# Router stretch with sixteen slab slots, interleaved first gathers and unread products; last combine moved ahead of the overflow branch

## What was changed

- The ring of slab slots has 16 slots in place of 14; the new ones lie where the norm's weight row, squares and router weights were, and open once both tiles of `h2` and the split router weights are there.
- Tile 0 of the second norm is completed before tile 1's residual sum on VectorE, and TensorE turns `h2` tile by tile into four banks in place of two, and multiplies by the router weights tile by tile.
- `keep_going(n)` issues n products of 512 columns into `pa` that nothing reads, at four places of the stretch.
- ScalarE copies the router product before it rounds `h2` for the gathers.
- The rank sums take operands of type float32r. The one-hots come before the gates on VectorE.
- The first gathers are interleaved with the slab products of the first expert; the turning of the gates and of the first one-hot stand before its last gate-and-up slab, and its next-group gathers behind that slab.
- The last combine stands ahead of the overflow branch; inside the branch's experts, the combine stands at their end. VectorE reads the branch's value before the experts.

```diff
-SLOTS = 14
+SLOTS = 16
-ROUTE, WROUTER, BDOWN, BRAW = 5632, 6656, 9216, 10240
+ROUTE, WROUTER, BDOWN, BRAW = 6144, 5120, 9216, 10240
...
-        slots += [freed[:, RING * part + q, :, :] for q in LAST for part in range(2)] + [w(H2, 2048, 4)]
+        slots += [freed[:, RING * part + q, :, :] for q in LAST for part in range(2)] + [w(LN2, 2048, 4), w(LN2 + 2048, 2048, 4), w(H2, 2048, 4)]
...
+                elif at in (SLOTS - 3, SLOTS - 2):
+                    sp.wait_ge(h2_ready, NT)
+                    sp.wait_ge(small_split, 2)
...
-            pe.wait_ge(h2_ready, 2)
+            def keep_going(count):
+
+                for _ in range(count):
+                    pe.matmul(pa[:, :], ones[:, :].bitcast(F32R), small[:, :, :].rearrange("p k n -> p (k n)"), start=True, stop=True)
+
             h2 = w(H2, 2048, NT)
-            turns_of_tokens(TURNS["h2"], lambda t, k: h2[:, t, P * k:P * (k + 1)], 4)
-            pe.wait_ge(turn_lo, 12 + 2 * G)
             pe.wait_ge(small_split, 2)
-            narrow_product(oT)
+            for r in range(4):
+                t, q = divmod(r, 2)
+                if q == 0:
+                    if t == 1:
+                        keep_going(10)
+                    pe.wait_ge(h2_ready, t + 1)
+                for m in range(4):
+                    mm = pe.transpose(h2_bank[r][:, P * m:P * (m + 1)], h2[:, t, P * (4 * q + m):P * (4 * q + m + 1)], ident[:, :])
+                mm.then_inc(turn_out, 1)
+            for t in range(NT):
+                pe.wait_ge(turn_lo, 8 + 2 * G + 2 * (t + 1))
+                for part in range(2):
+                    for k in range(KD):
+                        mm = pe.matmul(pb[0:64, P * t:P * (t + 1)], small[:, k, :], oT[part][:, k, P * t:P * (t + 1)],
+                                       start=part == 0 and k == 0, stop=part == 1 and k == KD - 1)
+            mm.then_inc(narrow_t_out, 1)
+            keep_going(2)
             narrow_back(1)
 
+            every = ones[:, :].bitcast(F32R)
+            keep_going(11)
             pe.wait_ge(chosen, 1)
...
             mm.then_inc(rank_out, 1)
+            keep_going(6)
...
-                for s in range(3):
+                for s in range(KD):
+                    if first:
+                        first_blocks(range(s + 2, min(s + 3, KD)))
+                        first_rows_in(s)
+                    if s == KD - 1 and first:
+                        turn_gates()
+                    if s == (KD - 1 if first else 3):
+                        turn_one_hot()
                     slab(s)
...
-            first_gather()
-            turn_gates()
+            first_blocks((0, 1))
             for e in range(EXPERTS):
                 expert(*divmod(e, TURNED), 0, e == 0)
+            for t in range(NT):
+                combine(EXPERTS // TURNED, 0, t)
             n_over = pe.value_load(over_i[0:1, 0:1], min_val=0, max_val=OVER // TURNED)
...
-            for t in range(NT):
-                combine(n_over + EXPERTS // TURNED, 0, t)
...
+            narrow_turned(2)
             for t in range(NT):
                 act.wait_ge(h2_ready, t + 1)
                 act.activation(h2s[0][:, t, :], w(H2, 2048, NT)[:, t, :], ACT.Copy).then_inc(h2_hi, 1)
-            narrow_turned(2)
...
-            dve.wait_ge(ln2_in, 16)
-            norm(resid, 16, w(LN2, D), w(H2, 2048, NT), h2_ready, 7)
+                if t == 0:
+                    dve.wait_ge(ln2_in, 16)
+                norm(resid, 16, w(LN2, D), w(H2, 2048, NT), h2_ready, 7, (t,))
```

More of the change, by code:

```diff
@@ L189, in decoder_layer @@
         over_values = over_mixer("over_values", work_at, 4608, [P, OVER], F32)
+        m_sel = over_mixer("m_sel", work_at, ROUTE, [P, NT, EXPERTS])
+        strict = over_mixer("strict", work_at, ROUTE + 512, [P, P])
         b_gu = over_mixer("b_gu", work_at, 7168, [P, D])
@@ L378, in silu_z_of @@
             return a.rearrange("p (t n) -> p t n", t=NT) if g < 2 else a
+        h2_bank = [pt[:, 0, :], pt[:, 1, :], pu[:, 0, :], pu[:, 1, :]]
         pt_all = pt[:, :, :].rearrange("p a n -> p (a n)")
@@ L884, in _ @@
+            keep_going(11)
             pe.wait_ge(chosen, 1)
[L885 to L889, removed]
+            pe.matmul(pb[:, 64:96], strict[:, :], m_sel[:, 0, :], start=True, stop=True)
+            pe.matmul(pb[:, 96:128], strict[:, :], m_sel[:, 1, :], start=True, stop=False)
@@ L890, in _ @@
+            pe.matmul(pb[:, 96:128], every, m_sel[:, 0, :], start=False, stop=True)
             for t in range(NT):
-                mm = pe.matmul(pb[:, 128:160], ones[:, :], m_sel[:, t, :], start=t == 0, stop=t == NT - 1)
+                mm = pe.matmul(pb[:, 128:160], every, m_sel[:, t, :], start=t == 0, stop=t == NT - 1)
             mm.then_inc(rank_out, 1)
+            keep_going(6)
             def gather(c, buf, dst):
@@ L900, in gather, with first_blocks @@
                 return mm
-            def first_gather():
-                for c in range(KD):
+            def first_blocks(blocks):
+                for c in blocks:
                     if c >= 2:
@@ L906, in first_gather, with first_rows_in, turn_gates @@
                     gather(c, 0, (pb, pa)[c % 2][:, 0:T]).then_inc(first_out[c % 2], 1)
+            def first_rows_in(c):
+                pe.wait_ge(first_read[c % 2], c // 2 + 1)
+            def turn_gates():
                 for q in range(2):
                     pe.wait_ge(first_read[q], KD // 2)
+                pe.wait_ge(gates_split, 1)
+                for t in range(NT):
+                    mm = pe.transpose(pa[:, P * t:P * (t + 1)], gate4[:, t, :, :].rearrange("p a e -> p (a e)").bitcast(F32), ident[:, :])
+                mm.then_inc(weights_t, 1)
             def open_accumulators(t):
@@ L1004, in expert, with into_tokens @@
                 opening(1)
-                for s in range(3):
-                    slab(s)
[L1007 to L1012, removed]
-                gather_next(1)
-                open_accumulators(0) if first else combine(i, j, 0)
+                for s in range(KD):
[6 more added lines that the diff above has]
+                        turn_one_hot()
+                    slab(s)
+                    if s == 5 and not first:
+                        gather_next(0)
+                if first:
+                    gather_next(0)
+                gather_next(1)
+                def into_tokens(t):
+                    if first:
+                        open_accumulators(t)
+                    elif not shift:
+                        combine(i, j, t)
+                into_tokens(0)
                 turn_act(0)
-                open_accumulators(1) if first else combine(i, j, 1)
+                into_tokens(1)
                 pe.wait_ge(gather_read, i * (2 * TURNED) + (2 * j + 2 + KD + KD * shift))
@@ L1024, in expert @@
                 down_slab(11)
-            def turn_gates():
-                pe.wait_ge(gates_split, 1)
-                for t in range(NT):
-                    mm = pe.transpose(pa[:, P * t:P * (t + 1)], gate4[:, t, :, :].rearrange("p a e -> p (a e)").bitcast(F32), ident[:, :])
-                mm.then_inc(weights_t, 1)
+                if shift:
+                    for t in range(NT):
+                        combine(i, j + 1, t)
             pe.wait_ge(bias_split, 2)
@@ L1299, in _ @@
             for r in range(4):
-                turned(TURNS["h2"] + r, oT[0][:, 2 * r:2 * r + 2, :], 2)
+                t, q = divmod(r, 2)
+                act.wait_ge(turn_out, TURNS["h2"] + r + 1)
+                act.activation(oT[0][:, 4 * q:4 * q + 4, P * t:P * (t + 1)], h2_bank[r].rearrange("p (a b) -> p a b", a=4),
+                               ACT.Copy).then_inc(turn_hi, 1)
+            narrow_turned(2)
             for t in range(NT):
@@ L1405, in turned_lo, with norm @@
                 dve.tensor_tensor(dst, pt[:, n % 2, :].rearrange("p (a b) -> p a b", a=2), hi_part, ALU.subtract).then_inc(turn_lo, 1)
-            def norm(src, st, weight, dst, ready, roots):
-                for t in range(NT):
+            def norm(src, st, weight, dst, ready, roots, tiles=range(NT)):
+                for t in tiles:
                     dve.wait_ge(root, roots + t)
@@ L1712, in _ @@
                 dve.tensor_tensor(v, pu[:, bank_of(n) + t, :], v, ALU.add).then_inc(x2_ready, 1)
-            dve.wait_ge(ln2_in, 16)
-            norm(resid, 16, w(LN2, D), w(H2, 2048, NT), h2_ready, 7)
+                if t == 0:
+                    dve.wait_ge(ln2_in, 16)
+                norm(resid, 16, w(LN2, D), w(H2, 2048, NT), h2_ready, 7, (t,))
             for r in range(4):
-                turned_lo(TURNS["h2"] + r, oT[1][:, 2 * r:2 * r + 2, :], oT[0][:, 2 * r:2 * r + 2, :])
+                t, q = divmod(r, 2)
+                dve.wait_ge(turn_hi, TURNS["h2"] + r + 1)
+                place = (slice(None), slice(4 * q, 4 * q + 4), slice(P * t, P * (t + 1)))
```

(38 more changed lines are left out.)

## What the kernel has to compute

```python
h2 = rms_norm(x, ln2_w[layer]).reshape(b * l, d)          # (256, 1024)
x = x + moe_ffn(h2, ...)

def moe_ffn(h, w_router, b_router, w_gate_up, b_gate_up, w_down, b_down):
    logits = jnp.matmul(h, w_router) + b_router           # (256, 32)
    top_vals, top_idx = lax.top_k(logits, TOP_K)          # TOP_K = 4
    gates = jax.nn.softmax(top_vals, axis=-1)
    ...
    def expert_block(args):
        xblk, e = args
        gu = jnp.matmul(xblk, w_gate_up[e]) + b_gate_up[e]   # (1024, 2048) per expert
        g = jnp.minimum(gu[:, 0::2], SWIGLU_LIMIT)
        u = jnp.clip(gu[:, 1::2], -SWIGLU_LIMIT, SWIGLU_LIMIT)
        act = (u + 1.0) * (g * jax.nn.sigmoid(SWIGLU_ALPHA * g))
        return jnp.matmul(act, w_down[e]) + b_down[e]        # (1024, 1024) per expert
    ...                                                      # sum of gate * output per token
```

## Where the time went without the edit

| | before |
|---|---|
| median of 3 runs | 1404.91 us (1403.96 to 1404.95) |
| the profiled execution's own time | 1406.36 us |
| its span | 1404.6 us |
| granted TensorE clock, mean | 0.989 |
| TensorE busy | 1288.4 us (92%) |
| VectorE busy | 456.0 us (32%) |
| ScalarE busy | 350.8 us (25%) |
| read from memory | 468.12 MB, 334 GB/s over the span |
| chain of waits by engine | DMA 49%, PE 44%, DVE 4% |

### One profiled run, no edit

The page is one execution under the profiler, slowest core; times in us unless marked ns, Lnnn a source line. Parts: engine busy times, 40 slices in busy tenths (PEclk is TensorE's granted clock), DMA queues, the critical chain, the costliest instruction groups (busy, mean ns, idle before and its releaser), DMA issues.

```text
span 1404.6 us, 16211 instructions
## 1 busy us (share of the span) xinstructions
PE 1288.4 (92%) x6657; PEld 656.2 (47%) x6657; DVE 456.0 (32%) x832; ACT 350.8 (25%) x588; POOL 48.9 (3%) x74
## 2 busy tenths in 40 slices
PE   5999999999996999999899899989899989999986
PEld 4877699888875333333333233323333323333322
DVE  4757767767865212112111111111111111111111
ACT  4655476457433111111111011111011101111100
POOL 3000001032110000000000000000000000000000
PEclk9999999999997999999999999999999999999998
DMA  8454345533395899999999999999999999999995
GB/s 260 144 174 135 104 152 181 180 121 128 128 356 232 331 422 420 421 421 421 421 422 420 421 422 421 421 421 421 421 421 420 421 421 421 422 422 421 421 421 242
DMA packets 87457, 470.30 MB, mean 335 GB/s; under 512 B 7573, under 2 KB 7649, under 8 KB 38225
## 3 DMA queue, kind: packets, MB, share of 16 engines
q1 hardware_dynamic: 85584, 464.02, 81.8%
q0 software_dynamic: 1792, 5.18, 1.4%
HBM read 468.12 MB, written 1.05 MB: 334 GB/s over the span
## 4 chain that ended last, share of the span: by engine, by line
DMA 49%; PE 44%; DVE 4%; ACT 1%; issue 1%; SPq 1%; DVEq 0%; ACTq 0%
DMA raw<-in_w_gate_up 18%; DMA freed<-in_w_gate_up 17%; PE pu L588 16%; PE pt L953 11%; DMA beyond_rows<-in_w_gate_up 8%; DMA work<-in_w_gate_up 6%; PE pu L626 5%; PE pb L966 4%; PE pt L652 1%; PE pb L898 1%; PE pt L804 1%; PE pa L816 1%; DVE w_lo L1387 1%; SPq L458 1%; PE pt L719 0%
## 5 line engine op out<-in xcount | busy, mean ns | idle before, releaser
L953 PE MATMUL pt<-freed,xeT 128*64 128x512 f32 x848 | 202.1, 603 | 24.3 <-DMA freed<-in_w_gate_up 23.9
L588 PE MATMUL pu<-w_hi,part_a 128*128 128x512 f32 x512 | 167.8, 400 | 7.3 <-DVE w_lo L1387 5.4
L953 PE MATMUL pt<-raw,xeT 128*64 128x512 f32 x600 | 145.2, 608 | 17.7 <-DMA raw<-in_w_gate_up 17.4
L1387 DVE TENSOR_TENSOR w_lo<-raw,w_hi 128x2048 fp32r<-128x2048 f32 x56 | 128.6, 2316 | 47.9 <-ACT w_hi L1067 47.9
L1795 DVE TENSOR_SCALAR gm<-pt 128x256 f32<-128x256 f32 x64 | 27.2, 425 | 324.3 <-PE pt L953 321.1
L953 PEld LDWEIGHTS pt<-freed,xeT 128*64 128x64 f32 x848 | 52.9, 136 | 145.2 <-issue 74.2
L1813 DVE SCALAR_TENSOR_TENSOR d_parts<-pb,g_row,d_parts 128x512 fp32r<-128x512 f32 x32 | 24.0, 751 | 269.7 <-ACT d_parts L1342 269.7
L1067 ACT ACTIVATE w_hi<-raw 128x2048 fp32r<-128x2048 f32 x56 | 105.7, 1907 | 23.1 <-PE pu L588 20.4
L588 PEld LDWEIGHTS pu<-w_hi,part_a 128*128 128x128 f32 x512 | 96.9, 189 | 31.2 <-issue 9.2
L966 PE MATMUL pb<-freed,actT 128*64 128x512 f32 x448 | 102.9, 598 | 0.1
L588 PE MATMUL pu<-w_lo,part_a 128*128 128x512 f32 x256 | 100.3, 392 | 0.0
(11 more groups left out here) (286 smaller groups left out, 1490.2 us busy)
## 6 DMA issues: line engine op xcount, KB each, us to landing
freed<-in_w_gate_up SPq DMA_DIRECT2D x106, 1024.0 KB, 26.9
raw<-in_w_gate_up SPq DMA_DIRECT2D x75, 1024.0 KB, 26.7
freed<-in_w_down SPq DMA_DIRECT2D x56, 1024.0 KB, 26.9
raw<-in_w_in SPq DMA_DIRECT2D x40, 1024.0 KB, 5.1
beyond_rows<-in_w_gate_up SPq DMA_DIRECT2D x38, 1024.0 KB, 26.9
raw<-in_w_down SPq DMA_DIRECT2D x36, 1024.0 KB, 27.1
work<-in_w_gate_up SPq DMA_DIRECT2D x19, 1024.0 KB, 26.6
gate_s<-in_w_gate_up SPq DMA_DIRECT2D x18, 1024.0 KB, 26.9
```

The lines of the kernel that those rows point to most:

```text
L588: last_mm = pe.matmul(dst, stat_parts[a], move_parts[b], start=first and q == 0, stop=last and q == 2)
L953: mm = pe.matmul(pt[ROWS * b:ROWS * (b + 1), u, :], xe[:, s, :], rows[:, at:at + N], start=False, stop=s == KD - 1, skip_group_check=True)
L1387: dve.tensor_tensor(w_lo[:, g % RING, :, :], raw[:, g % RAW, :, :], w_hi[:, g % RING, :, :], ALU.subtract).then_inc(lo_ready, 1)
```

## A guess before measuring

The prediction took memory transfers to bound the kernel from the first expert on. Transfers resuming 11.8 us earlier, 5.0 for two slots and 2.0 at the end sum to 18.8 us: 1404.9 to 1386.1 us, range 1381.5 to 1391.5.

## On the chip

The edit saved 0.62% of the run time.

| | before | after |
|---|---|---|
| median | 1404.93 us (4 runs, 1403.96 to 1406.56) | 1396.63 us (4 runs, 1395.11 to 1397.24) |
| ratio, 95% interval | | 0.9938 (0.9921 to 0.9955) |
| span of the profiled execution | 1404.6 us | 1395.5 us |

The kernel is 8.3 us faster, where 18.8 us were forecast; 1396.63 us lies above the stated range.

What follows compares the result with a forecast made beforehand.

Steps and rivals of the forecast that it cites:

- what bounds: From the first expert on, memory bounds the kernel at 421 GB/s; the end moves as the transfers' idle time moves.
- the two slots: In the router stretch, two more slots hold 2 slabs, 5.0 us of transfers, open well before the queue runs dry.
- the one-hots: In the router stretch, the one-hots (start 451.37 us before the change) were estimated about 4.5 us earlier.
- the logits: Before the one-hots: tile-wise turning and a faster router product, with the h2 split behind, gain only about 2 us.
- the rank sums: Before the one-hots: rank sums in the cheaper type give about 1.5 us.
- from the one-hots to the first slab: Slab 0 waits for one gathered block in place of eight and the gates: some 7.3 us more saved.
- The warm clock: TensorE's clock in the router stretch: being warm gives some tenths of a us toward earlier one-hots.
- little should be given back: After transfers resume about 11.8 us earlier, waits alternate transfers and slab products throughout, so little of the gain is lost.
- the tail: At the end, 1.97 us of issue before the last combine falls away, counted as 2.0 us.
- The other side: Unread products and delayed split hold up the router, in-order slot waits idle transfers: 1409 us; chance of slower 0.02.

## Afterwards

### Why the prediction was right in direction and wrong in size

**Main cause of the measured 8.3 us.** The transfers of slabs set the end, and they were idle for less time. Counted from the start of the last residual sum on VectorE, as the time ahead of it varied from trace to trace, the last gate-and-up slab lands 7.7 us earlier (951.2 to 943.5 us). Two more slots alone, put into the kernel before, bring 5.2 us of landing and a time of 1399.51 us against 1404.93. The rest of the router work adds only 2.5 us, though the first slab is used 8.2 us earlier, because with the first gathers interleaved with slab products the transfers stop a second time, and that gives most of it back.

**Right: what bounds, and the two slots.** The forecast said that the end moves as the transfers' idle time moves, and gave the slots 5.0 us. They gave 5.2 us when tried alone. The transfers ran at 421 GB/s after the router stretch in every trace. The Trainium skill, "DMA: Bandwidth & Descriptors", section "Where 436 GB/s comes from", puts the ceiling of the 16 ports at 435 GB/s, and says that for transfers from memory a lower limit binds, about 358 GB/s per core. The 421 GB/s measured here, with one core at work, are 97% of the first and above the second: the trace agrees with the first only, and the measurement decides.

**Right: the one-hots.** The one-hot matrices were forecast 4.5 us earlier. `p_tr` starts 16.5 us behind the residual sum in place of 21.0, with the split of `h2` in the way as foreseen. The parts were less exact than the sum: VectorE takes up the logits 2.9 us earlier (11.8 in place of 14.7 us), where about 2 were forecast, and the rank sums took 1.1 us in place of 2.4, where 1.5 were forecast.

**Mis-sized: from the one-hots to the first slab.** The forecast had slab 0 wait for one gathered block in place of eight, and 7.3 us saved. Measured from the start of `p_tr` to the end of slab 0: 10.8 us before, 7.1 us after, 3.8 us saved. Six unread products stood on the path until 449.16 us, 1.2 us behind the end of the one-hots, at half the clock; and not one block but three blocks and the bias opening stand ahead of slab 0 in TensorE's order: beside the one block that the forecast counted, 0.85, 0.85 and 0.77 us (the bias opening stood there before the change too, with 0.47 us at full clock). The warm clock, for which the forecast had some tenths, was not there: TensorE had waited 2.92 us for `m_sel`, and the granted clock of 446 to 450 us is 0.50, that is 1.2 GHz, although 11 unread products had run just ahead of that wait. The Trainium skill, "TensorE: Matmul & The Clock Gate", section "What's actually happening", says that the gate passes half or all of the pulses by how busy TensorE has recently been; the clock here agrees, with 0.93 from 442 to 446 us, around the wait, 0.50 behind it and 1.00 from 452.5 us, after some 6 us of unbroken products.

**The step that failed: "little should be given back".** The forecast took transfers to run without a break once they resumed. In the changed kernel slabs 0 to 7 free their places from 454 to about 472 us, and the next place comes free only when the first down slab is used, at 479.6 us; SyncE waited 7.5 us for it, and the transfers moved 8 GB/s from 478 to 480 us. The time from slab 0 used to the last landing shows the price: 914.2 us in the kernel before with 16 slots and 914.1 us with all gathers ahead, but 920.0 us in the changed kernel, some 5.8 us more. Worked out from the windows at 421 GB/s, 3.3 us of it are missing from 478 to 482 us; most of the rest is missing while slabs 0 to 7 are used, as from 472 to 476 us at 307 and 336 GB/s. Why the transfers ran slower there no run shows, but the ring still was full by 478 us, so faster ones would only have stopped sooner.

That the last moment with a full ring decides can be tested by counting. At that moment the slabs that have landed are the slots plus the slabs used before: 14 in the kernel before, 16 with two more slots or with all gathers ahead (slab 0 used), and 24 in the changed kernel (slab 8 used). At 2.49 us for each further slab up to the 380th, the last gate-and-up slab, an estimate gives 943.4, 938.5, 932.5 and 935.4 us; measured were 951.2, 946.1, 940.0 and 943.5 us, later by 7.5 to 8.1 us in all four.

The first down slab is so late because the gathering of five blocks and the turning of the gates now lie among the first expert's slabs, and VectorE's overflow scalars and its read of their value (469.3 to 471.7 us) come behind them, ahead of what the expert's activation needs. Slab 8 is used 48.7 us behind the residual sum, only 1.4 us less than before, while slab 0 gained 8.2. With all gathers and the gates put back ahead of the first slab, slab 0 came 2.3 us later but slab 8 4.5 us earlier and the last landing 3.5 us earlier; the kernel took 1395.2 us. That execution also had the full clock in its gathers, which the changed kernel had not, so how much of the 3.5 us is the order alone is not settled: an estimate at half the clock leaves 0.8 us (the one-hots at 16.5 us, 1.2 us for the unread products and 10.8 us as in the kernel before put slab 0 at 28.5 us, and the landing 914.2 us later at 942.7 us). By that estimate the interleaving gained the first slab 4.9 us and the end nothing. That the second stop goes with the order is shown.

**Right in sum for the wrong reason: the tail.** The forecast was 2.0 us for moving the last combine ahead of the branch. From the last landing to the end of the span the traces show 23.0 us before and 21.2 after, 1.8 us less. But with the combine put back behind the branch the gap ahead of it was 0.43 us, against 0.04, the time from the last landing to the end 21.0 us, and the time of the kernel 1396.36 us. So the move shortens the gap by 0.4 us at most, and none of it is seen at the end. A second trace of the kernel before had a gap of 0.79 us where the first had 1.97, and 21.5 us from the last landing to the end: that the forecast came near 1.8 us is luck.

**The account**, from the traces: first slab 8.2 us earlier, slots 5.2 us, less 5.8 us for the second stop and the slower filling ahead of it, makes 7.6 us, where 7.7 were measured; the tail of these two traces gives 1.8, and the mixer half of this execution ran 0.45 us later: with the 7.7, 9.1 us, the difference of the spans. The medians differ by 8.3 us. The forecast had 11.8, 5.0, nothing given back, and 2.0.

**The other side** named in the forecast, unread products and in-order waits that make the kernel slower, did not come, though six unread products did hold the gathers up by 1.2 us. Without the unread products slab 0 and slab 8 were used when they were (23.5 and 48.7 us behind the residual sum), and the last landing was 942.2 us in place of 943.5. The median of 1399.89 us is no measure of them, as the mixer half ahead of the change was 5.5 us later in that trace.

### What to carry to other kernels

Where transfers fill a ring and set the end, count by slabs: at each moment when the ring can run full, places plus slabs used so far is the most that can have landed, and the last such moment decides, not the first. An earlier first use pays only if the whole stretch of uses behind it moves too; work taken from ahead of a stage and put inside it can turn one stop into two. Compare traces from an instant behind which only the change differs, when the stretch ahead of it varies by more than the effect.

### What the runs showed of the hardware

- Eleven unread products of 512 columns ahead of a wait of 2.92 us did not reliably hold TensorE's clock. Behind that wait the granted clock was 0.50 in the changed kernel, and the six unread products took 2.75 us on the chain of waits; in the execution with all gathers ahead, with the same products and the same wait of 2.92 us, it was 1.00, and they took 1.65 us. What made the difference is not shown. The wait in the changed kernel, and the windows of the other execution:

```profile
445.28 0.28 PE L911 MATMUL pb<-m_sel,strict 128*128 128x32 f32 x1 [2.92 <-DVE m_sel L1799]
```

```profile
444.00:448.00 4.00, 1.08 (x8) 1.02 (x8) 3.27 (x17) 0.21 (x1) 0.00 (x0) 1.00 1.01 408
448.00:452.00 4.00, 3.19 (x18) 2.23 (x17) 3.57 (x13) 0.77 (x2) 0.00 (x0) 1.00 0.21 88
```

- The router products of half the width cost more per column than the clock alone explains: 16 of 128 columns took 1.19 us at full clock (74 ns each, 0.58 ns per column); in the kernel before, 16 of 256 columns took 3.67 us at half the clock (229 ns each, 0.90 ns per column, of which half is 0.45).
- The gap between VectorE's last output part and the last combine was 1.97 and 0.79 us in two executions of the same kernel before. No run here shows why.
